# Sums of weight blocks made on GpSimd from two plain loads, and ada rows moved ahead of two blocks

### Which function is being tuned?

```python
def squared_relu_mlp(h, w_up, w_down):
    return jnp.square(jax.nn.relu(h @ w_up)) @ w_down      # 1024 -> 4096 -> 1024

mod = silu(c) @ ada_w[l] + ada_b[l]                         # 6 x 1024 values per layer
...
h = modulate(rmsnorm_2(x, norm_g[l, 2]), sh_f, sc_f)
y = squared_relu_mlp(h, mlp_up_w[l], mlp_down_w[l])
x = x + g_f * rmsnorm_2(y, norm_g[l, 3])
```

### What was edited?

SyncE now loads both blocks of a21 + a22, the second into a new buffer `w_part`, and loads a21 alone into `w_diff`. GpSimd adds: `w_raw` = `w_raw` + `w_part`, and `w_diff` = `w_diff` + the a11 block in the ring. The waits follow: `w_part` is reloaded when the sum before it is made, and a11's slot and the next sum's loads wait for `diff_made`. In the stages ahead of a quads stage, the rows of the modulation are spread over the first six blocks and not over all eight, and GpSimd loads them ahead of the sum accordingly. The space for descriptors of GpSimd's transfers is halved.

```diff
+        w_part = sb("w_part", [P, D])
...
-            def load_sum(n, quad, follows):
+            def load_parts(n, quad, follows):
                 if follows:
                     sp.wait_ge(sum_made, 2 * quad - 1)
+                    sp.wait_ge(diff_made, quad)
                     sp.wait_ge(wlo_done, n - U_A - QUAD + U_A11 + 1)
                 else:
                     sp.wait_ge(wlo_done, n + 1 - RAW)
-                sp.dma_start(w_raw[:, n % RAW, :], wstream[SOURCE[n][1][0]]).then_inc(sum_begun, 16)
+                sp.dma_start(w_raw[:, n % RAW, :], wstream[SOURCE[n][1][0]]).then_inc(parts_loaded, 16)
+                if quad:
+                    before = last_of(U_A, n)
+                    sp.wait_ge(raw_loaded[before % RAW], 16 * (before // RAW + 1))
+                sp.dma_start(w_part[:, :], wstream[SOURCE[n][1][1]]).then_inc(parts_loaded, 16)
...
-                    sp.dma_start(w_diff[:, :], wstream[SOURCE[n + U_D - U_A][1][0]]).then_inc(diff_begun, 16)
+                    sp.dma_start(w_diff[:, :], wstream[SOURCE[n + U_D - U_A][1][1]]).then_inc(diff_loaded, 16)
...
                 elif SOURCE[n - RAW][0] is not None:
                     sp.wait_ge(sum_made, 2 * (SOURCE[n - RAW][2] + 1))
+                    sp.wait_ge(diff_made, SOURCE[n - RAW][2] + 1)
...
-            def weight_sums(n, k):
+            def first_sum(n, k):
                 slot = (n + U_A) % RAW
-                pool.wait_ge(sum_begun, 16 * (k + 1))
-                pool.dma_start(w_raw[:, slot, :], wstream[SOURCE[n + U_A][1][1]], accum_op=ALU.add).then_inc(sum_loaded, 16)
-                pool.wait_ge(sum_loaded, 16 * (k + 1))
-                pool.sem_inc(raw_loaded[slot], 16)
-                pool.wait_ge(diff_begun, 16 * (k + 1))
-                pool.dma_start(w_diff[:, :], wstream[SOURCE[n + U_D][1][1]], accum_op=ALU.add).then_inc(diff_loaded, 16)
+                pool.wait_ge(parts_loaded, 32 * (k + 1))
+                pool.tensor_tensor(w_raw[:, slot, :], w_raw[:, slot, :], w_part[:, :], ALU.add).then_inc(raw_loaded[slot], 16)
+
+            def last_sum(n, k):
+                m = n + U_A11
+                pool.wait_ge(diff_loaded, 16 * (k + 1))
+                pool.wait_ge(raw_loaded[m % RAW], 16 * (m // RAW + 1))
+                pool.tensor_tensor(w_diff[:, :], w_diff[:, :], w_raw[:, m % RAW, :], ALU.add).then_inc(diff_made, 1)
...
                 if s.get("ahead"):
-                    upto = s["at"]["ada"] + s.get("rows", 0) * (s["nblk"] - AHEAD) // s["nblk"]
+                    upto = s["at"]["ada"] + s.get("rows", 0) * (s["nblk"] - AHEAD) // (s["nblk"] - 2)
...
-                    weight_sums(s["at"]["n"] + s["nblk"], s["at"]["quad"])
+                    first_sum(s["at"]["n"] + s["nblk"], s["at"]["quad"])
                 if s["kind"] == "quads":
-                    for q in range(1, QUADS):
-                        weight_sums(s["at"]["n"] + q * QUAD, s["at"]["quad"] + q)
+                    for q in range(QUADS):
+                        if q:
+                            first_sum(s["at"]["n"] + q * QUAD, s["at"]["quad"] + q)
+                        last_sum(s["at"]["n"] + q * QUAD, s["at"]["quad"] + q)
...
-                        act.wait_ge(diff_loaded, 16 * (quad + 1))
+                        act.wait_ge(diff_made, quad + 1)
...
-                    weighted(at_["ada"] + t.b * rows // s["nblk"], at_["ada"] + (t.b + 1) * rows // s["nblk"])
+                    over = s["nblk"] - 2 if s.get("ahead") else s["nblk"]
+                    weighted(at_["ada"] + min(t.b, over) * rows // over, at_["ada"] + min(t.b + 1, over) * rows // over)
...
-    nc = bacc.Bacc("TRN2", target_bir_lowering=False, num_devices=1, dynamic_dma_scratch_size=8192)
+    nc = bacc.Bacc("TRN2", target_bir_lowering=False, num_devices=1, dynamic_dma_scratch_size=4096)
```

More of the change, by code:

```diff
@@ L558, in build @@
         dve_settled = sem("dve_settled")
-        sum_begun, diff_begun = sem("sum_begun"), sem("diff_begun")
-        sum_loaded, diff_loaded = sem("sum_loaded"), sem("diff_loaded")
+        parts_loaded, diff_loaded, diff_made = sem("parts_loaded"), sem("diff_loaded"), sem("diff_made")
         sum_made = sem("sum_made")
@@ L822, in _ @@
                     if not follows:
-                        load_sum(n, quad, False)
+                        load_parts(n, quad, False)
                     if quad:
                         sp.wait_ge(wlo_done, last_of(U_D, n) + 1)
-                    sp.dma_start(w_diff[:, :], wstream[SOURCE[n + U_D - U_A][1][0]]).then_inc(diff_begun, 16)
+                    sp.dma_start(w_diff[:, :], wstream[SOURCE[n + U_D - U_A][1][1]]).then_inc(diff_loaded, 16)
                     continue
                 if u == U_A12 and follows:
-                    load_sum(n + U_A, quad, True)
+                    load_parts(n + U_A, quad, True)
                 sp.wait_ge(wlo_done, n + 1 - RAW)
```

### What did one profiled run look like?

One profiled execution on the slowest core, in us unless ns is written; L12 is line 12 of the kernel. 1 busy time (PEld: TensorE's weight loads), 2 busy tenths in 40 slices (PEclk: granted clock), 3 DMA queues, 4 the chain that ended last, 5 costly groups with the idle time before them and its releaser, 6 DMA issues. The chain is left out here.

```text
span 1737.4 us, 23695 instructions
## 1 busy us (share of the span) xinstructions
PE 1713.6 (99%) x9000; PEld 1431.2 (82%) x9000; DVE 1254.3 (72%) x1869; ACT 685.2 (39%) x1051; POOL 120.1 (7%) x182
## 2 busy tenths in 40 slices
PE   9999999999999999999999999999999999999998
PEld 8777777888888888888898989887767889898987
DVE  7866555766666676877886868678675887777766
ACT  5236544322222253234544343344534453434341
POOL 0000000011011000100200000002000010000001
PEclk9999999999999999999999999999999999999999
DMA  7321112666566533653264646431411336364541
GB/s 253 106 97 38 43 55 67 199 207 229 193 206 229 193 110 112 234 179 118 63 178 126 183 131 185 166 121 49 139 49 40 107 94 172 98 170 107 163 167 49
DMA packets 67299, 235.77 MB, mean 136 GB/s; under 512 B 7808, under 2 KB 9984, under 8 KB 67008
## 3 DMA queue, kind: packets, MB, share of 16 engines
q1 hardware_dynamic: 46800, 161.24, 27.4%
q0 software_dynamic: 20112, 72.62, 15.2%
q10 hardware_dynamic: 288, 0.59, 0.1%
HBM read 231.55 MB, written 2.10 MB: 134 GB/s over the span
## 5 line engine op out<-in xcount | busy, mean ns | idle before, releaser
L1347 DVE TENSOR_TENSOR w_lo<-w_raw,w_hi 128x1024 fp32r<-128x1024 f32 x307 | 375.2, 1222 | 104.8 <-ACT w_hi L925 98.0
L925 ACT ACTIVATE w_hi<-w_raw 128x1024 fp32r<-128x1024 f32 x307 | 322.3, 1053 | 308.7 <-PE psum L2270 142.7
L2268 PE MATMUL psum<-h_hi,w_hi 128*128 128x512 f32 x1056 | 411.8, 390 | 0.0
L2269 PE MATMUL psum<-h_lo,w_hi 128*128 128x512 f32 x1056 | 410.9, 389 | 0.0
L2270 PE MATMUL psum<-h_hi,w_lo 128*128 128x512 f32 x1056 | 410.8, 389 | 0.0
L2268 PEld LDWEIGHTS psum<-h_hi,w_hi 128*128 128x128 f32 x1056 | 198.3, 188 | 41.7 <-issue 0.5
L2270 PEld LDWEIGHTS psum<-h_hi,w_lo 128*128 128x128 f32 x1056 | 198.2, 188 | 41.3
L2269 PEld LDWEIGHTS psum<-h_lo,w_hi 128*128 128x128 f32 x1056 | 198.3, 188 | 41.3 <-issue 0.5
L1358 DVE SCALAR_TENSOR_TENSOR ada_raw<-ada_raw,c_row 128x1024 f32<-128x1024 f32 x112 | 136.0, 1219 | 5.8 <-DMA ada_raw<-in_ada 5.8
L2268 PE MATMUL psum<-hid_hi,w_hi 128*128 128x512 f32 x344 | 133.8, 389 | 0.0
L2269 PE MATMUL psum<-hid_lo,w_hi 128*128 128x512 f32 x344 | 133.8, 389 | 0.0
(11 more groups left out here) (376 smaller groups left out, 2875.5 us busy)
## 6 DMA issues: line engine op xcount, KB each, us to landing
w_raw<-in_wstream SPq DMA_DIRECT2D x283, 512.0 KB, 4.1
ada_raw<-in_ada POOLq DMA_DIRECT2D x112, 512.0 KB, 4.0
w_diff<-in_wstream SPq DMA_DIRECT2D x12, 512.0 KB, 5.8
w_raw<-in_wstream POOLq DMA_DIRECT2D x12, 512.0 KB, 5.5
w_diff<-in_wstream POOLq DMA_DIRECT2D x12, 512.0 KB, 5.4
x<-in_xT SPq DMA_DIRECT2D x8, 256.0 KB, 5.4
outT<-x SPq DMA_DIRECT2D x16, 128.0 KB, 1.8
con<-in_consts SPq DMA_DIRECT2D x1, 1032.0 KB, 9.5
```

What stands on the lines that cost most here:

```text
L925: act.activation(w_hi[:, slot, :], w_raw[:, slot, :], ACT.Copy).then_inc(whi_done, 1)
L1347: dve.tensor_tensor(w_lo[:, slot, :], w_raw[:, slot, :], w_hi[:, slot, :].bitcast(F32), ALU.subtract).then_inc(wlo_done, 1)
L2268: pe.matmul(bank, w_hi[:, slot, w], hi[:, ra + k, :], start=k == 0, stop=False)
L2269: pe.matmul(bank, w_hi[:, slot, w], lo[:, ra + k, :], start=False, stop=False)
```

### How long did it take before?

| what | before |
|---|---|
| time, median of 3 runs | 1738.54 us (1738.35 to 1739.76) |
| time of the profiled execution | 1739.29 us |
| its span | 1737.4 us |
| TensorE busy | 1713.6 us (99%) |
| VectorE busy | 1254.3 us (72%) |
| ScalarE busy | 685.2 us (39%) |
| GpSimd busy | 120.1 us (7%) |
| granted TensorE clock, mean | 0.997 of full speed |
| data moved | 235.77 MB, mean 136 GB/s |

### What was predicted before the run?

TensorE was taken to bound the kernel, busy 1713.6 of 1737.4 us. Of 5.0 us of waits, 2.3 and 1.8 us gained make 4.1, less 0.4 us for the additions: 1734.8 us, range 1733.0 to 1738.3.

### Faster or slower?

The kernel now needs 0.63% more time.

The changed kernel took 1750.14 us (median of 4 runs, 1748.83 to 1750.82), the kernel before 1739.11 us beside it. The ratio is 1.0063 with a 95% interval of 1.0045 to 1.0080: slower by 11 us, where 3.7 us less were forecast.

The account below looks back on a forecast made before the run.

Parts of the forecast that it names:

- That TensorE bounds the kernel and only the junctions (the starts of the stages of seven products) count: Whole kernel: TensorE busy 1713.6 of 1737.4 us, so only its waits at the starts of stages of seven products can be regained.
- The gain of the rows, 4.1 us: Two stages with four rows each ahead of products: up to 2.3 us from one junction, 1.8 us from the other.
- the 5.0 us of waits: TensorE's waits at the starts of stages of seven products: 2.0 us for hid_lo in two, 3.0 us for y in four.
- Off the path, and little slowing of VectorE: The 24 additions on GpSimd: claimed off the path, hardly slowing VectorE; 0.4 us taken off the gain.
- The four stages without rows should not move: Four of the six stages ahead of seven products, those without rows: claimed to change by nothing.
- The duration of an addition, 2.6 us: Each GpSimd addition of 128x1024: estimated at 2.6 us, from 1.29 us seen for 128x512.
- The way to the other side: SBUF-only additions slow VectorE to half pace, a third reaching full junctions: some 10 us more, about 1745 us; slower: 0.07.

### Why was the prediction wrong?

It was wrong in the sign of the whole (1734.8 us forecast, 1750.14 measured, 1739.11 for the kernel before), by one term: the additions on GpSimd were taken to lie off the path and to cost 0.4 us, and they cost some 16 us (ratios to the kernel before of 1.0063 with them and 0.9972 without them). The main cause is that an addition on GpSimd holds up those VectorE instructions that read two tiles of SBUF and begin while it runs, until it is done: 36.0 us of VectorE time in the changed kernel. This delays the remainders of the hidden activations (hid_lo), for which TensorE waits. The four stages of seven products that have no rows of the modulation ahead of them lost 10.95 us by it, some 1.7 us of them (an estimate from the granted clock) through a fall of TensorE's clock after such a wait; without the additions they lost 0.0. With the additions left out of the changed kernel, and everything else of the change in it, it took 1732.76 us against 1738.04 of the kernel before; with twelve useless additions put into the kernel before, it took 1744.11 us.

- **That TensorE bounds the kernel and only the junctions (the starts of the stages of seven products) count** held. When each matmul is paired with the same one of the kernel before, the difference of their starts, the lag, does not change between or behind the six stages by more than 0.1 us.
- **The gain of the rows, 4.1 us,** came out, in part by luck. It was added up from a row that moves (1.3 us) and a wait for a row's load that goes with the accumulating transfers (0.99 us) at one junction, and 1.8 us at the other. With the rows alone moved, that wait stayed (1.09 us), and the two stages with rows ahead of them still got 1.82 + 2.25 = 4.07 us shorter in the trace; the kernel took 1732.99 us. With no accumulating transfers in GpSimd's queue and no additions in it either, the wait for the row's load went too, and the two stages gained 3.01 + 2.54 = 5.6 us, more than the 5.0 us of waits that the forecast took as all there was to gain. Where the rest came from stays open. By the medians that second part is worth nothing that can be told (1732.76 against 1732.99).
- **"Off the path, and little slowing of VectorE", for which 0.4 us were taken off,** was the step that failed. It was read from one overlap in which GpSimd added 128x512 in 1.29 us while VectorE ran two instructions at their usual pace. Those read one of their inputs from PSUM, so they had only one tile of SBUF as input. Of the 62 VectorE instructions that overlap an addition of GpSimd in the kernel before, 60 are of that kind. The other two were not longer either, but one of them had begun ahead of the addition and the other met only its last 0.04 us. So that trace could not show the price; the instructions that the new additions would meet, w_lo, pair_sum and sums_lo, are another kind, and a profile names their inputs (w_lo<-w_raw,w_hi). The Trainium skill, page "SBUF — State Buffer", section "Who interferes with whom", says that a VectorE instruction with two inputs in SBUF contends with a GpSimd instruction that reads SBUF, that one with at most one such input does not, outside some faster modes of VectorE (the two-port modes), and that the one which comes first keeps the shared ports for its whole instruction while the other is blocked. The traces here agree: in the changed kernel all 24 held instructions have two inputs in SBUF and began during an addition, and none of the 83 with an input in PSUM was held. A held instruction ends about its own usual time after the addition: 0.29 us after it where it usually takes 0.43 us, 1.08 us after it where it takes 1.22 us.
- **"The four stages without rows should not move"** followed from that step and fell with it: they lost 4.45, 3.81, 1.37 and 1.33 us. VectorE works without a gap in the last two blocks ahead of the products, so that a held instruction there delays hid_lo. TensorE waited up to 2.7 us in one piece. In the first of the four its granted clock then fell (0.89 and 0.94 of full in two stretches of 10 us), which is about the 1.75 us by which the 4.45 exceed that wait.
- **The duration of an addition, 2.6 us,** was near: 2.41 us where no VectorE instruction with two inputs in SBUF was under way as it began, 2.56 to 3.39 us where one was.
- **The way to the other side** named a slowing of VectorE by additions that stay in SBUF and gave about 1745 us; slower had a chance of 0.07. Its two factors were off: VectorE does not run at half its pace, it stands still, though only for the two-input kind, and the loss falls in the stages without rows more than at the junctions with rows (with the additions and the rows where they were, 3.79, 4.98, 1.37 and 1.01 us against 1.07 and 0.27).
- **The two parts do not add up,** and much of what is missing is clock. The rows alone gave 5.05 us (1738.04 to 1732.99), the sums alone cost 12.8 us (1738.04 to 1750.80), both together cost 11.0 us (1739.11 to 1750.14) and not 7.7. In the traces the two stages with rows changed by -4.07 us with the rows alone, +1.33 with the sums alone and -0.06 with both, so 2.7 us are missing there. In the first of the two the parts add up nearly (-1.82 + 1.07 against -0.58). In the second 2.5 us are missing (-2.25 + 0.27 against +0.52), and there the granted clock fell in the changed kernel (some 1.7 us, estimated from its shares of 0.89 and 0.94) and not in either part alone. The mean granted clock of all runs points the same way: 0.996 to 0.997 in the four of the changed kernel, 0.998 to 0.999 with the sums alone. For the rest, one reason is seen but not measured alone: moving the rows brought GpSimd to its second addition earlier (956.33 instead of 967.56 us in the first of the two), out of the products and into the stretch where VectorE has no gap. There a w_lo took 2.83 us instead of 1.22. Another w_lo, of 3.43 us, was held by the first addition, wherever the rows stood.

Some 1 us of the profiled executions (0.9 to 1.4) lies elsewhere. At 88 to 98 us the granted clock was 0.83 of full in the profile of the kernel before and 1.00 in those of the changed kernel, of that without additions and of that with the rows alone, ahead of all that was changed. Why it differs from one execution to another stays open.

### What carries over to other kernels?

Before work is moved to GpSimd because it is idle, list which VectorE instructions it will meet, and count their inputs in SBUF: an overlap with instructions that read PSUM says nothing of those that read two tiles of SBUF. Such an addition can cost VectorE most of its duration (up to 2.2 us for one of 2.8 us here), so it belongs where VectorE has a gap, and a change that lets GpSimd run earlier can bring it out of the gap. And run the parts of a change by themselves: here one of two was worth 5 us, and the other hid it.

### What did the runs show of the hardware that had not been expected?

The hold goes both ways and takes whole instructions. Groups of GpSimd's additions in the kernel after (busy us, mean ns):

```profile
L864 POOL TENSOR_TENSOR w_raw<-w_raw,w_part 128x1024 f32<-128x1024 f32 x12 | 35.8, 2980 | 241.7 <-DMA w_part<-in_wstream 241.7
L871 POOL TENSOR_TENSOR w_diff<-w_diff,w_raw 128x1024 f32<-128x1024 f32 x12 | 31.6, 2637 | 40.5 <-DMA w_diff<-in_wstream 40.4
```

Both are the same addition; the first met VectorE instructions with two inputs in SBUF already under way more often (11 of 12 against 7 of 12), and is 0.34 us longer on average. A VectorE instruction of 0.43 us became one of 2.50 us. The hold is recorded as busy time of the held instruction and not as idle time ahead of it: VectorE's busy time rose from 1254.3 to 1289.6 us with the same 1869 instructions. ScalarE, which read SBUF all the time, did not feel it: its w_hi of 128x1024 took 1053 ns on average before and after.

A short wait of TensorE can cost more than itself. Mean granted clock from the start of the first stage on, and from that of the third (windows of the kernel after: us, busy time and instructions of each engine, granted clock, DMA share, GB/s):

```profile
872.00:882.00 10.00, 7.30 (x52) 7.09 (x52) 9.13 (x13) 5.32 (x7) 1.54 (x1) 0.89 0.43 157
882.00:892.00 10.00, 10.00 (x81) 10.00 (x80) 8.53 (x10) 3.21 (x4) 3.43 (x2) 0.94 0.49 159
1046.00:1056.00 10.00, 8.23 (x58) 7.91 (x58) 9.13 (x13) 5.54 (x7) 1.53 (x1) 0.89 0.44 157
1056.00:1066.00 10.00, 10.00 (x81) 10.00 (x81) 8.52 (x10) 3.30 (x4) 3.31 (x2) 0.94 0.51 159
```

In the kernel before the clock was 1.00 at these places. A part of these stretches ran at 1.2 instead of 2.4 GHz, though TensorE had been busy without a gap (12.00 of 12 us) ahead of its wait of 2.7 us, or of 1.8 us in the third stage. By an estimate from the shares a fall costs some 1.7 us. Not each such wait is followed by one: with the sums alone changed, TensorE waited 2.7 us in the first stage as well, and the clock stayed at 1.00:

```profile
872.00:882.00 10.00, 7.31 (x61) 7.11 (x60) 9.13 (x13) 5.24 (x7) 1.25 (x1) 1.00 0.45 157
```

In that execution it fell in the fourth stage instead (0.83 at 1436 to 1446 us), where the kernel after, with a wait of 2.7 us too, kept 1.00. So the change of a single stage, read from one execution each, is uncertain by such a fall.
